# A fused two-block transformer kernel: where in the program five of the modulation chunks are computed

## The diff under test

Four of the nine chunks stay in the first attention, at a slower pace. Two move to the second projection, two to the third stage's projection and one to the query projection. Their pieces are interleaved, two at a time, behind single weight pieces of the stream; VectorE adds them up between its other work there, and TensorE makes the small products between units. The columns of mod and amp are finished where their chunks are. The weight pieces of a projection are no longer neighbours in the stream, so lists of piece numbers take the place of a base plus an offset (left out below).

```diff
+ADA6, ADA9, ADA12 = range(22, 30), (4, 5, 6, 7, 12, 13, 14, 15), (7, 8, 9, 10)
...
-    load("ada", 72)
+    load("ada", 32)
     load("nsa_out", 8)
-    for name, count in (("dq", 8), ("dk", 8), ("dv", 8), ("dz", 8), ("dil_out", 8), ("q2", 4), ("k2", 1), ("v2", 1), ("cc", 4), ("cu", 4), ("cb", 4), ("out2", 8),
-                        ("wq", 16), ("subkeys", 2)):
-        load(name, count)
+
+    def with_modulation(pieces, units):
+        for u, name in enumerate(pieces):
+            load(name)
+            if u in units:
+                load("ada", 2)
+
+    with_modulation(["dq"] * 8 + ["dk"] * 8 + ["dv"] * 8 + ["dz"] * 8, ADA6)
+    load("dil_out", 8)
+    with_modulation(["q2"] * 4 + ["k2", "v2"] + ["cc"] * 4 + ["cu"] * 4 + ["cb"] * 4, ADA9)
+    load("out2", 8)
+    with_modulation(["wq"] * 16, ADA12)
+    load("subkeys", 2)
...
-            total = sums[:, chunk % 2, :]
+            total = sums[:, chunk % sums.shape[1], :]
...
-        NSA_ADA = 9 * KD
-        ada_pace, ada_after, due = (0, 0, 0.5, 0.75, 1.0), [], 0.0
+        NSA_ADA = 4 * KD
+        ada_pace, ada_after, due = (0, 0.1, 0.2, 0.3, 0.4), [], 1e-6
         for unit in nsa_units:
             due += ada_pace[len(unit[3])]
...
         def ada_pe(pe, n):
-            for chunk in range(9):
+            for chunk in range(4):
...
-                dve.tensor_tensor(mod[:, 24:96], ps[:, 7, 24:96], S("adab")[:, 24:96], ALU.add).then_inc(e_mod, 1)
+                dve.tensor_tensor(mod[:, 24:56], ps[:, 7, 24:56], S("adab")[:, 24:56], ALU.add).then_inc(e_mod, 1)
                 dve.wait_ge(e_mod, 1)
-                for i, (col, g) in enumerate(((32, "ng1"), (56, "n1g"), (80, "n2g"))):
-                    v = note("dve", dve.scalar_tensor_tensor(out=amp[:, 1 + i, :], in0=mod[:, col:col + 8], scalar=1.0,
-                                                             in1=S(g), op0=ALU.add, op1=ALU.mult))
-                dve.wait_ge(dve_step, v)
-                dve.tensor_tensor(amp[:, 2, :], amp[:, 2, :], S("fg"), ALU.mult)
+                dve.scalar_tensor_tensor(out=amp[:, 1, :], in0=mod[:, 32:40], scalar=1.0, in1=S("ng1"),
+                                         op0=ALU.add, op1=ALU.mult)
...
+        ada_sum6 = area(21504, 2, PIECE)
+        mod_taken = sem("mod_taken")
...
+                    if u == 25:
+                        rope_dil[4].wait(pe, 16)
+                        ada_chunk(pe, 7, ada_sum6, 4)
+                    elif u == 30:
+                        ada_chunk(pe, 8, ada_sum6, 4)
                     if u >= 3:
                         feature_unit(pe, units6[u], u % 4, h_parts)
...
                 for v in range(8):
+                    for j in range(2 * v, 2 * v + 2):
+                        ada_piece(dve, 7 * KD + j, ada_sum6)
                     dve.wait_ge(v_turned, v + 1)
                     dve.tensor_copy(vd[:, :, v * P:(v + 1) * P],
                                     ps[:, 6 + v % 2, :].rearrange("p (a b) -> p a b", b=P)).then_inc(v_taken, 1)
+                dve.wait_ge(ada_taken, 9)
+                dve.tensor_tensor(mod[:, 56:72], ps[:, 4, 56:72], S("adab")[:, 56:72], ALU.add).then_inc(mod_taken, 1)
+                dve.wait_ge(mod_taken, 1)
+                v = note("dve", dve.scalar_tensor_tensor(out=amp[:, 2, :], in0=mod[:, 56:64], scalar=1.0, in1=S("n1g"),
+                                                         op0=ALU.add, op1=ALU.mult))
+                dve.wait_ge(dve_step, v)
+                dve.tensor_tensor(amp[:, 2, :], amp[:, 2, :], S("fg"), ALU.mult)
...
+                    if u in (12, 17):
+                        rope_two[4].wait(pe, 5)
+                        ada_chunk(pe, 9 + u // 17, ada_sum9, 5)
...
                 n2.dve_gain(dve)
+                for j in range(8):
+                    ada_piece(dve, 9 * KD + j, ada_sum9)
                 dve.wait_ge(q_sum, 1)
...
                 for u in range(4):
-                    dve.wait_ge(piece_used, used_of(base9 + 10 + u + 1))
+                    for j in range(2 * u, 2 * u + 2):
+                        ada_piece(dve, 10 * KD + j, ada_sum9)
+                    dve.wait_ge(piece_used, used_of(units9[10 + u] + 1))
                     left9(dve, 6 + u)
...
+                dve.wait_ge(ada_taken, 11)
+                dve.tensor_tensor(mod[:, 72:88], ps[:, 5, 72:88], S("adab")[:, 72:88], ALU.add).then_inc(mod_taken, 1)
+                dve.wait_ge(mod_taken, 2)
+                dve.scalar_tensor_tensor(out=amp[:, 3, :], in0=mod[:, 80:88], scalar=1.0, in1=S("n2g"),
+                                         op0=ALU.add, op1=ALU.mult)
...
+                    if u == 16:
+                        ada_chunk(pe, 11, ada_sum12, 5)
...
+                    for j in {5: range(0, 4), 7: range(4, 8)}.get(u, ()):
+                        ada_piece(dve, 11 * KD + j, ada_sum12)
                     out12(dve, "dve", u)
+                ada_take(dve, 11, 5)
```

More of the change, by code:

```diff
@@ L332, in ada_chunk @@
                 col = chunk * KD + b
-                mm = pe.matmul(ps[:, bank, col:col + 1], sums[:, chunk % 2, b * P:(b + 1) * P],
+                mm = pe.matmul(ps[:, bank, col:col + 1], sums[:, chunk % sums.shape[1], b * P:(b + 1) * P],
                                C("ones")[:, 0:1], start=True, stop=True)
@@ L1243, in build @@
             attention("nsa", block, nsa_units, WORK, nsa_finish, nsa_finish_pool, ada_pe, ada_dve,
-                      ada_list[-1] + 1 + R, [(ks_pad, qr[:, 0:2, :])])
+                      ada_list[7 * KD - 1] + 1 + R, [(ks_pad, qr[:, 0:2, :])])
         def out_projection(tag, block, at, ready, gate_cols, dve_before, pe_before, act_before, norm,
@@ L1603, in build @@
         va9, sd9 = area(18952, cols9), area(18992, cols9)
-        rs9 = area(21512, 5, T)
-        vt9 = area(21000, T)
+        rs9 = area(21760, 5, T)
+        vt9 = area(21248, T)
         v9_turned = sem("v9_turned")
@@ L1617, in build @@
                               rope2[:, 0, :], rope2[:, 1, :], 4, lambda eng, r: eng.wait_ge(q_norm, r + 1))
-        base9 = PIECES["q2"][0]
+        units9 = [n for name in ("q2", "k2", "v2", "cc", "cu", "cb") for n in PIECES[name]]
+        ada_sum9 = area(19200, 2, PIECE)
         with phase() as block:
@@ L1626, in _ @@
                 n2.pe_spread(pe)
-                feature_group(pe, range(base9, base9 + 3), (0, 1, 2), h_parts, n2.done)
+                feature_group(pe, units9[0:3], (0, 1, 2), h_parts, n2.done)
                 for u in range(1, 18):
@@ L1631, in _ @@
                     if u >= 3:
-                        feature_unit(pe, base9 + u, u % 4, h_parts)
+                        feature_unit(pe, units9[u], u % 4, h_parts)
+                    if u in (12, 17):
+                        rope_two[4].wait(pe, 5)
+                        ada_chunk(pe, 9 + u // 17, ada_sum9, 5)
                     if u == 9:
@@ L1666, in _ @@
             def _(act):
-                split_hi(act, base9)
+                split_hi(act, units9[0])
                 n2.act_root(act)
-                split_hi(act, base9 + 1)
-                split_hi(act, base9 + 2)
+                split_hi(act, units9[1])
+                split_hi(act, units9[2])
                 n2.act_upper(act)
                 for u in range(15):
-                    split_hi(act, base9 + u + 3)
+                    split_hi(act, units9[u + 3])
                     if u >= 10:
                         continue
-                    act.wait_ge(piece_used, used_of(base9 + u + 1))
+                    act.wait_ge(piece_used, used_of(units9[u] + 1))
                     b = ps[:, u % 4, :]
@@ L1697, in _ @@
                 for u in range(18):
-                    split_lo(pool, base9 + u)
+                    split_lo(pool, units9[u])
                     if 8 <= u < 13:
@@ L1751, in _ @@
                     dve.wait_ge(dve_step, v)
-                    dve.wait_ge(piece_used, used_of(base9 + 14 + u + 1))
+                    dve.wait_ge(piece_used, used_of(units9[14 + u] + 1))
                     dve.tensor_tensor(conv[:, u, :], ps[:, (14 + u) % 4, :], conv[:, u, :],
                                       ALU.mult).then_inc(ev9["dve"].sem, 1)
+                dve.wait_ge(ada_taken, 11)
[3 more added lines that the diff above has]
+                                         op0=ALU.add, op1=ALU.mult)
         o10 = area(0, TT, 512)
@@ L1891, in build @@
         k_sum = sem("k_sum")
-        base12, sub12 = PIECES["wq"][0], PIECES["subkeys"][0]
+        units12, sub12 = PIECES["wq"], PIECES["subkeys"][0]
+        ada_sum12 = area(16384, 1, PIECE)
         RAWS = 3
@@ L1900, in _ @@
                 ask_pieces(sp, N_PIECES)
-                sp.wait_ge(piece_used, used_of(base12 + 16))
+                sp.wait_ge(piece_used, used_of(units12[15] + 1))
                 for m in range(RAWS):
@@ L1907, in _ @@
                 n3.pe_spread(pe)
-                feature_group(pe, range(base12, base12 + 3), (0, 1, 2), h_parts, n3.done)
```

(17 more changed lines are left out.)

## The program it belongs to

```python
def adaln_norm(x, c, g, w_ada, b_ada):
    mod = jax.nn.silu(c) @ w_ada + b_ada
    shift, scale, gate = jnp.split(mod, 3, axis=-1)
    h = rms_norm(x, g) * (1.0 + scale[:, None, :]) + shift[:, None, :]
    return h, gate[:, None, :]
...
    for i in range(DEPTH):
        h, gate = adaln_norm(x, c, norm_g[i], ada_w[i], ada_b[i])
...
        x = x + gate * y
```

## The kernel as it stood

| what | value |
|---|---|
| time, median of 3 runs | 2369.14 us (2362.18 to 2375.37) |
| the profiled execution's own time | 2366.45 us |
| its span | 2364.7 us |
| granted clock, mean | 0.975 |
| TensorE busy | 2251.7 us (95%) |
| VectorE busy | 1519.5 us (64%) |
| ScalarE busy | 917.4 us (39%) |
| GpSimd busy | 1313.3 us (56%) |
| DMA, mean | 208 GB/s |

### Its profile

One profiled execution on the slowest core, in us unless ns is written; L12 is line 12 of the kernel. 1 busy time (PEld: TensorE's weight loads), 2 busy tenths in 40 slices (PEclk: granted clock), 3 DMA queues, 4 the chain that ended last, 5 costly groups with the idle time before them and its releaser, 6 DMA issues.

```text
span 2364.7 us, 31984 instructions
## 1 busy us (share of the span) xinstructions
PE 2251.7 (95%) x11853; PEld 1965.8 (83%) x11853; DVE 1519.5 (64%) x2899; ACT 917.4 (39%) x1513; POOL 1313.3 (56%) x691
## 2 busy tenths in 40 slices
PE   5999999889999889998999999999999999999999
PEld 4788787777778778777899999999999778777877
DVE  6526878544314533642299999999993666666765
ACT  2224555332237432533233333455554333333332
POOL 0532010236431234124268888766666999999996
PEclk9999999889999889998999999999999999999999
DMA  7243646322220212022158878899998999999996
GB/s 265 89 131 110 203 163 211 111 75 89 80 71 1 72 64 79 19 72 91 62 172 298 281 264 282 288 376 343 329 345 309 337 340 349 339 345 342 345 341 246
DMA packets 164474, 492.40 MB, mean 208 GB/s; under 512 B 15072, under 2 KB 64608, under 8 KB 162912
## 3 DMA queue, kind: packets, MB, share of 16 engines
q1 hardware_dynamic: 107872, 305.79, 37.6%
q0 software_dynamic: 36864, 134.23, 15.7%
q10 hardware_dynamic: 19584, 50.34, 5.6%
HBM read 437.87 MB, written 52.43 MB: 207 GB/s over the span
## 4 chain that ended last, share of the span: by engine, by line
POOL 21%; PE 15%; DVE 12%; issue 1%; DMA 1%; ACT 0%; DVEq 0%; ACTq 0%; POOLq 0%
POOL t_split L2239 13%; PE ps L2095 10%; POOL arena L2260 8%; PE ps L2113 4%; PE ps L2131 2%; DVE arena L2326 1%; DVE arena L2317 1%; DVE arena L2318 1%; DVE arena L2357 1%; DVE arena L2322 1%; DVE arena L2313 1%; DVE rope L2295 1%; DVE arena L2352 1%; DVE norm_rows L2295 1%; DVE arena L2295 1%
## 5 line engine op out<-in xcount | busy, mean ns | idle before, releaser
L2239 POOL TENSOR_TENSOR t_split<-t_raw,t_split 128x1024 fp32r<-128x1024 f32 x256 | 625.3, 2444 | 138.9 <-ACT t_split L2165 135.2
L240 POOL TENSOR_TENSOR w_split<-ring,w_split 128x1024 fp32r<-128x1024 f32 x113 | 273.2, 2421 | 508.9 <-ACT w_split L232 497.6
L2095 PE MATMUL ps<-h_hi,t_split 128*128 128x384 f32 x2048 | 537.0, 338 | 5.5 <-ACT e_gel L2171 3.0
L2131 PE MATMUL ps<-t_split,w_split 128*128 128x512 f32 x2304 | 531.5, 391 | 9.3 <-POOL t_split L2239 7.8
L2131 PEld LDWEIGHTS ps<-t_split,w_split 128*128 128x128 f32 x2304 | 429.7, 188 | 111.0 <-POOL t_split L2239 20.0
L264 PE MATMUL ps<-h_hi,w_split 128*128 128x512 f32 x1440 | 464.8, 398 | 0.0
L2165 ACT ACTIVATE t_split<-t_raw 128x1024 fp32r<-128x1024 f32 x256 | 270.7, 1058 | 359.9 <-DMA t_raw<-v_table 213.2
L2095 PEld LDWEIGHTS ps<-h_hi,t_split 128*128 128x128 f32 x2048 | 373.2, 189 | 7.9 <-POOL t_split L2239 4.4
L2095 PE MATMUL ps<-h_lo,t_split 128*128 128x384 f32 x1024 | 343.7, 336 | 0.0
L264 PEld LDWEIGHTS ps<-h_hi,w_split 128*128 128x128 f32 x1440 | 270.3, 188 | 61.7 <-issue 6.0
L264 PE MATMUL ps<-h_lo,w_split 128*128 128x512 f32 x720 | 280.6, 390 | 0.0
(11 more groups left out here) (316 smaller groups left out, 3219.2 us busy)
## 6 DMA issues: line engine op xcount, KB each, us to landing
ring<-w_stream SPq DMA_DIRECT2D x219, 512.0 KB, 3.3
t_raw<-u_table SPq DMA_DIRECT2D x128, 512.0 KB
t_raw<-v_table SPq DMA_DIRECT2D x128, 512.0 KB
gelu_scratch<-e_gel ACTq DMA_DIRECT2D x128, 192.0 KB
gates_scratch<-arena ACTq DMA_DIRECT2D x8, 3072.0 KB
arena<-gelu_scratch SPq DMA_DIRECT2D x32, 768.0 KB, 5.3
arena<-gates_scratch SPq DMA_DIRECT2D x32, 768.0 KB
xT<-x_in SPq DMA_DIRECT2D x2, 1024.0 KB, 11.3
```

Of the source, the lines that this page charges most:

```text
L240: pool.tensor_tensor(w_split[:, i % RS, 1, :], ring[:, n % R, :], w_split[:, i % RS, 0, :].bitcast(F32), ALU.subtract).then_inc(lo_done, 1)
L2095: mm = pe.matmul(ps[:, 6 + n % 2, 0:NT], t_split[:, n % RAWS, u, k * P:(k + 1) * P], h_parts[h][:, k, P:T], start=(k + u + h == 0), stop=( ...
L2131: mm = pe.matmul(ps[:, 2 * i + half, :], w_split[:, b % 2, w, at:at + P], t_split[:, m % RAWS, v, half * 512:(half + 1) * 512], start=(n + ...
L2239: pool.tensor_tensor(t_split[:, m % RAWS, 1, :], t_raw[:, m % RAWS, :], t_split[:, m % RAWS, 0, :].bitcast(F32), ALU.subtract).then_inc(t_ ...
```

## Measured

The edit cost 0.87% of the run time.

The changed kernel takes 2389.04 us (median of 5, 2384.55 to 2396.34) against 2368.24 us before (5 runs, 2362.18 to 2375.37): a ratio of 1.0087, with an interval of 1.0069 to 1.0105. It is slower by about 21 us. The profiled execution has a span of 2382.8 us, 18.1 us more than the one before. It is the fastest of the five, so the trace shows 18.1 of the 20.8 us.

What follows compares the result with a forecast made beforehand. The prediction took TensorE to bound the first attention. It summed -14 (attention) + 10 (products) + 2 (late product, stage ends) + 16.5 (second projection) = +14.5 us, so 2383 us, with 2358 to 2397 holding it 8 times in 10.

Steps and rivals of the forecast that it cites:

- the waits: Second projection: TensorE waits some 4.5 us for a value copy at every second of five units, 3 waits, 13.5 us.
- the lower clock: Second projection: about 3 us more, for TensorE running at a lower clock after standing still.
- The first attention is bound by TensorE: First attention: VectorE is freed of about 50 us, but the stage gets only 14 us shorter.
- The products' share of the forecast: First attention: TensorE loses the small products of five of nine chunks, 5/9 of 17.6, about 10 us.
- a further 4 us: First attention: some 4 us come back where VectorE set the pace and the granted clock stood at 0.96.
- The products come back in the projections: Projections: the five chunks' products cost 10 us on busy TensorE; a late product and finishing columns at stage ends add 2.
- the pair's two multiply-adds: Second projection: VectorE adds up two modulation pieces at 1.31 us each, within a chain of about 10.5 us before TensorE continues.
- In the other two projections the pieces come in time: Third stage's and query projections: modulation pieces land before they are needed, so no waits were counted there.

## Review

### Why the prediction was right, and where its sizes were off

The forecast was 2383 us, 14.5 us slower; 2389.04 was measured, 20.8 us slower. The direction and the mechanism held, and two terms of the sum, the waits and the lower clock, were too small. Other terms erred the other way and made up for over half of that, so it is in part luck that the total came within about 6 us.

**The main cause.** In the second projection VectorE takes two modulation pieces ahead of each copy of a value unit, and TensorE may not go more than two value units beyond the copies. The pair is loaded only once a weight piece, split late, has freed a slot of the four-buffer ring, so the copy behind it is done only 12.3 us after the end of a unit, where TensorE is back after about 6. The stage grew by 32.4 us (205.1 to 237.6). With VectorE's pairs put three copies later and nothing else changed, it took 208.5 us and the kernel 2357.57 us, a ratio of 0.9964 (0.9943 to 0.9984) to the kernel before: the order of two operations on VectorE turned a gain of 0.4% into a loss of 0.9%. With each pair's pieces one weight piece earlier in the stream instead, and VectorE's order as changed, the three waits went from 6.3 to 6.5 us down to 0.4 to 0.9 and the kernel took 2358.35 us.

**The first attention is bound by TensorE, so most of VectorE's freed time is worth nothing: right.** Forecast were 14 us from some 50 freed. The multiply-adds in it fell by 45.6 us (82.4 to 36.8), and VectorE's idle time behind scores rose by 28.5 (36.2 to 64.7); the stage ended 16.4 us sooner in the profiled execution. In the traces of the four kernels with the same program up to there (the change and three variants that differ only later) it ended between 9 and 16 us sooner than before (428.9 to 436.5 against 445.3 us), so the size is known only to within that. The products' share of the forecast, 10 us, is borne out: they took 17.6 us of TensorE in this attention before and 7.5 after. That a further 4 us came from VectorE's pace and the granted clock is not shown: the clock was 0.93 over the attention before (225 to 445 us) and 0.94 after (225 to 429).

**The products come back in the projections: right in kind, too large.** Forecast were 12 us with the stage ends. Measured are 3.4 us in the second projection (208.5 less 205.1, once the waits are out of it), 3.4 in the third stage's and 0.7 in the query projection, 7.5 in all. A chunk's product is 1.84 us at the full clock.

**Three waits, at every second unit: right in number and place, too small in size.** Forecast were 4.5 us each; the trace has 6.36, 6.46 and 6.27, 19.1 us in all. The step that was mis-sized is the pair's two multiply-adds, put at 1.31 us each. They took 4.56 us, as the second one ran beside GpSimd's split of the next weight piece: it is recorded with 3.17 us, and the split with 3.41 instead of 2.40. Two pairs of the same stretch with no split beside them took 2.67 us each (at 633.15 and 675.03). The difference, 4.56 less 2.62 or 1.9 us, is what the forecast of the wait lacks.

The second multiply-add of the pair on VectorE's timeline, in the changed kernel:

```profile
648.47 3.17 DVE L338 SCALAR_TENSOR_TENSOR arena<-ring,csil,arena 128x1024 f32<-128x1024 f32 x1
```

**The clock behind the waits: right in kind, three times too small.** Forecast were 3 us. With the waits filled by matmuls whose result nothing reads, the waiting stayed, the granted clock in the stretch rose from 0.88 to 0.98, and the kernel took 2379.22 instead of 2389.04 us, with no execution of the one as slow as the fastest of the other: the lower clock cost about 10 us. In the traces the stage went from 237.6 to 229.1 us, though filler and idle time together were 1.3 us longer than the waits had been, which is 9.8 for the clock as well. The stage adds up: 19.1 of waits, 3.4 of products and 10 of clock are 32.5, against 32.4 in the trace.

**In the other two projections the pieces come in time: right.** They grew by 3.4 and 0.7 us, no more than their products. With the second projection's two chunks put back into the first attention and the other three left where the change put them, the kernel took 2360.52 us, a ratio of 0.9966 (0.995 to 0.9982).

**What made the sum come out short.** Against the trace, the forecast had waits 5.6 us and clock 7 us too small; products 4.5 us too large and the attention's gain about 2 too small. By the trace the shares are 16.4 won in the attention, 32.4 lost in the second projection, 4.1 lost in the two later projections and about 1.5 won between them, 18.6 at the start of the experts. The 2 us between that and the 20.8 of the medians lie outside this trace, which is of the fastest execution of the changed kernel.

### What to carry to other kernels

Work that is put into an engine's idle time has a place in that engine's program, and whatever stands behind it there waits for its data too: follow the loading chain of the guest (which slot, freed by whom, how long until it lands) up to the next instruction that another engine waits for, and compare it with the time that engine needs to get there. If the guest is late, move it behind that instruction, or move its load ahead; here the first took 29 of the lost 32 us off the stage, the second 24. Price a wait on TensorE at more than its length: here three waits of 6.4 us cost 10 us more in lower clock, half of their own length.

### What the hardware showed that was not expected

- A multiply-add on VectorE with both tensors in SBUF and a subtraction on GpSimd hold each other up. In the changed kernel VectorE began a pair of multiply-adds at 647.08 us, and GpSimd the split of a weight piece at 647.15; the first multiply-add ended at about 648.4, the split at 650.56 (3.41 us, alone 2.40), the second multiply-add at 651.6 (3.17 us, alone 1.28). These times fit turns of whole instructions to within 0.4 us: had the split run its 2.40 us from 648.4 and the second multiply-add its 1.28 behind it, they would have ended at 650.8 and 652.0. The Trainium skill, page "SBUF — State Buffer", section "Who interferes with whom", states that a VectorE instruction with two SBUF inputs contends with a GpSimd instruction that reads SBUF, under an exclusive lock; this trace agrees, with the numbers above.
- TensorE's clock fell to the lower level around waits of 6.3 to 6.5 us, and stayed near the upper one (0.98 granted) when the same time was filled with matmuls. The Trainium skill, page "TensorE: Matmul & The Clock Gate", section "What's actually happening", puts it that the throttled state is the default and activity releases it; the filled waits agree, with 9.8 us won.
